# Four raw weight buffers, weight sums two weights sooner and gate rows spread out in a decoder layer on one core

## The chip, the core and the metric

One core of a Trainium2 chip runs the whole kernel. The metric is the device time of one execution in microseconds; of several executions the median counts. Names of engines: TensorE (PE in the profile) multiplies, VectorE (DVE) adds and evicts, ScalarE (ACT) copies and applies functions, GpSimd (POOL) takes part of the elementwise work, SyncE (SP) issues most of the loads and stores.

## The reference

One layer of a hybrid decoder for 2048 prompt tokens and 32 sample tokens, all in float32: a norm, one input projection, a recurrent cell with exponential gates (mLSTM) beside a short convolution, an output projection, a gated feed-forward network (FFN) and an embedding that is gated per token. Cut to what matters here:

```python
a = rmsnorm(x, g_mix)
u = a @ w_in                      # q, k, v, gates, output gate, B, C, h
h = mlstm_chunkwise(q, k, v, i, f, C0, n0, m0)
x = x + concat(sigmoid(o) * headnorm(h), B * conv3(C * h)) @ w_out
f = rmsnorm(x, g_ffn)
x = x + (silu(f @ w_gate) * (f @ w_up)) @ w_down
x = x + sigmoid(x @ w_pg) * rmsnorm(pe @ w_ple, g_ple)
```

## The kernel before

The tokens go through in three groups of 704 (the last one holds the 32 sample tokens), two blocks of 352 each. A product in float32 is made of three matmuls, high by high, low by high and high by low parts (L605 to L607). The projections are done by Strassen's scheme in Winograd's form: for 256 columns of weights (a *pair*) there are seven products P1 to P7, each of twelve matmuls. The stages of a group are: twelve pairs of the input projection with the gates' columns, the output projection (out 0 and out 1 interleaved as a *duo*, then out 2 and out 3), the embedding's projection, the FFN (gate 0 and up 0 as a duo, then a pair gate p and a pair up p for p = 1 to 10, with a down projection between the two of every odd p), and four pairs of the last gate.

**Weights.** Each product needs one *entry*: a 128x512 operand of weights split into a high and a low part. Entries lie in a ring of five (`wring`, `RING`). SP loads the raw weights of a pair, 1 MB, into one of two buffers `wraw` (L1084), where load r waits until the low parts of load r-2 are made. In group 0, VectorE forms the four sums that the scheme needs from the raw quarters: S1 = A21 + A22 (L1775), S2 = S1 - A11 (L1783), S3 = A11 - A21 (L1787) and S4 = A12 - S2 (L1791). ScalarE makes the high part of each entry (L1298), GpSimd the low part (L2694), and SP stores both to `weight_parts` in DRAM (L1092). Groups 1 and 2 load those parts again and need no sums. Where two pairs are interleaved in a duo, S2 is formed in place over S1 and so waits until GpSimd has made the low part of S1; S4 is written over A11 and waits for A11's low part.

**Order of VectorE's work.** It is written out by hand. After each product's evictions one call of `ahead()` forms the sum, if there is one, that entry number e needs, and e runs ahead of the products by a constant: before the groups start, `AHEAD + 1` = 5 calls are made, so sums are five entries ahead of TensorE.

**Evictions.** In a pair the products P6 (L1855) and the one of L1862 write the intermediate sums `t` and `u`, L1828 to L1853 and L1871 the others; in a duo P6 is L1912, P2 is L1934 and the rest L1898 to L1927. Operands are split by `qhi` (ScalarE, L1316) and `qlo` (VectorE, L1801).

**Gates.** Between the evictions of the input projection, VectorE works on rows of 704 tokens for the gates, in steps s (one per product): `gate_bias` at s = 7, `row_masks` at 8, `gate_logs` at 11, `gate_scans` (L2082 to L2086) at 13, `gate_weights` (L2105 to L2116) at 15 and `gate_parts` at 17.

**Around the embedding.** `embedding` (VectorE) adds the last row sums of the output projection, calls `ahead()` three times, makes `means` of squares (L2374), from which GpSimd makes the roots, and then forms the normed operands (`f_normed`, L2384) for the FFN. In the FFN, `hidden_low` (L2433) makes low parts of the hidden layer.

Of the kernel before, what the change touches and what calls it, by code (L numbers as in the profile page):

```python
# [7 lines left out]
F32 = mybir.dt.float32  # L8
# [3 lines left out]
P = 128  # L12
# [21 lines left out]
COL_H = COL_C + 512  # L34
RING = 5
AHEAD = 4
SPARE_PAIRS = {3: 0, 5: 4, 7: 8, 9: 12}
SPARE_SUMS = ("S1", "S3", "S2", "S4")
# [128 lines left out]
def build(nc, x_prompt, x_sample, p_prompt, p_sample, state_C, state_n, state_m, state_conv, g_mix, w_in,  # L167
# [36 lines left out]
    w0 = R0 + 8 * SLOT  # L204
    wraw = [at(f"wraw{p}", [P, 2048], F32, w0 + p * 8192) for p in range(2)]
    spare_raw = at("spare_raw", [P, 2048], F32, w0 + 20480 + RING * 4096 + 5632)
# [78 lines left out]
    y_sums = keep("y_sums", [P, 3, 2])  # L285
    y_roots = keep("y_roots", [P, 3])
    assert cursor[0] <= nc.sbuf_usable_end, (cursor[0], nc.sbuf_usable_end)
    y_end = [at(f"y_end{p}", [P, D], F32, R0 + p * 4096) for p in range(3)]
# [27 lines left out]
    end, duo_raws = {}, []  # L316
    n_sums, n_prepared, n_landed = [0], [0], [0, 0]
    n_kept, n_loads, kept_as = [0], [0], {}
    weight_parts = nc.dram_tensor("weight_parts", (5 * 42, P, 1024), F32, kind="Internal").ap()

    def add_raw(pieces):

        r = len(raws)
        raws.append(pieces)
        end[r] = 0
        n_landed[r % 2] += 16 * len(pieces)
        raw_landed.append(n_landed[r % 2])
        return r, wraw[r % 2]

# [174 lines left out]
    with ExitStack() as ctx:  # L504
        bank = [ctx.enter_context(nc.psum_tensor(f"bank{b}", [P, 512], F32)) for b in range(8)]

        def sem(name):
# [3 lines left out]
            sem(n) for n in ("gains_in", "consts_in", "consts_made", "eps_made"))  # L511
        landed = [sem("landed_even"), sem("landed_odd")]
        parts_kept, parts_loaded = [sem(f"parts_kept{j}") for j in range(6)], [sem(f"parts_loaded{j}") for j in range(6)]
# [558 lines left out]
        def _(sp):  # L1072
            n_raw = [0]

            def raw():

                r = n_raw[0]
                n_raw[0] += 1
                if r >= len(raws):
                    return  # L1080
                if r >= 2:
                    sp.wait_ge(lo_done, raw_end[r - 2])
                for where, src in raws[r]:
                    sp.dma_start(wraw[r % 2][:, where].rearrange("p (k n) -> p k n", k=src.shape[1]), src)\  # L1084
                        .then_inc(landed[r % 2], 16)

# [179 lines left out]
        def _(act):  # L1266
# [8 lines left out]
            def one_ahead():  # L1275
# [17 lines left out]
                if w.first:  # L1293
                    act.wait_ge(landed[w.raw % 2], raw_landed[w.raw])
                if w.total:
# [437 lines left out]
        def _(dve):  # L1733
# [31 lines left out]
            def one_ahead():  # L1765
# [5 lines left out]
                for name, r, v, where, turn, first, second in sums_at.get(e, ()):  # L1771
                    if name == "S1":
                        dve.wait_ge(landed[r % 2], raw_landed[r])
                        wait_buffer(first)
# [294 lines left out]
            def gate_logs(q):  # L2069
# [31 lines left out]

            def gate_weights(q):
                T, TP = q.T, q.TP
                dve.wait_ge(parts_clear, NTILE * (q.n + 1))
                link(nc.vector.tensor_tensor(R1[0:NH, 0:T], B[0:NH, 0:T], M[0:NH, 0:T], sub))  # L2105
                link(nc.vector.tensor_tensor(CS[0:NH, 0:T], G[0:NH, 0:T], B[0:NH, 0:T], sub))
                whole = TP // P * P
                spans = [(0, whole, P, 0)]
# [154 lines left out]
            def in_after(q):  # L2263
                def after(s):
# [67 lines left out]
            def out_corner(q, i):  # L2332
                def corner(c, b):
                    if (c, b) == (0, 0) and i in (0, 2):
                        dve.wait_ge(reload0 if i == 0 else reload1, 16 * (q.n + 1))
                return corner
# [255 lines left out]
            in_part(q, "T2")  # L2592
            for e in range(AHEAD + 1):
                ahead()
# [291 lines left out]
```

## Time and profile before

| | us |
|---|---|
| median of 3 executions | 2596.02 (2595.84 to 2604.43) |
| the profiled execution, whole | 2602.42 |
| its span in the trace | 2600.5 |
| busy in the span: TensorE | 2474.7 (95%) |
| VectorE | 1488.8 (57%) |
| GpSimd | 1015.0 (39%) |
| ScalarE | 905.7 (35%) |

The span is divided as follows: group 0 to about 970 us, group 1 to about 1800, group 2 to the end. An idle time is shown in brackets behind the instruction that ended it, with what released that instruction. In rows of the DMA queues (SPq) the second number is the time that the queue took to issue, not the time to landing. `x2` behind a row means that two instructions were merged, and the duration is that of both.

### The profile page before, as it was taken

The numbers are of one execution on the slowest core, as the hardware profiler recorded it, in microseconds if no ns is written. First come the engines' busy times: TensorE is split into PE (matmuls) and PEld (weight loads), VectorE is DVE, ScalarE is ACT, GpSimd is POOL, SyncE is SP. The second block draws the span as 40 slices with busy tenths as digits, with TensorE's granted clock in tenths as the row PEclk, the third lists the DMA queues.
The fourth block names the chain that finished last, engine by engine and source line by source line (L and its number), as shares of the span: only waits on it lengthen the run. The fifth ranks groups of instructions, "written<-read, shape, count | busy, mean of one in ns | idle before, by whom it ended". The sixth has DMA issues, their size and how long they took to land.

```text
span 2600.5 us, 41074 instructions
## 1 busy us (share of the span) xinstructions
PE 2474.7 (95%) x15829; PEld 2413.1 (93%) x15829; DVE 1488.8 (57%) x2305; ACT 905.7 (35%) x1688; POOL 1015.0 (39%) x784
## 2 busy tenths in 40 slices
PE   7898888999999999999999999999999999999998
PEld 7888778999999998999999999998899999999997
DVE  8667977666555683476543333468357654333355
ACT  5344443343334543334322121354134431212133
POOL 6555645576666341222322122333122232322233
PEclk9999989999999999999999999999999999999999
DMA  6556545586666746575555545575657555564545
GB/s 210 195 189 226 209 141 190 179 283 217 211 218 229 235 148 213 169 251 167 182 165 200 175 147 173 178 235 171 190 184 250 175 181 173 192 206 158 172 145 172
DMA packets 285044, 501.02 MB, mean 193 GB/s; under 512 B 18427, under 2 KB 182612, under 8 KB 284342
## 3 DMA queue, kind: packets, MB, share of 16 engines
q1 hardware_dynamic: 212182, 273.59, 31.2%
q10 hardware_dynamic: 72672, 224.82, 26.3%
q8 instruction: 129, 2.11, 0.3%
q14 instruction: 61, 0.50, 0.1%
HBM read 374.70 MB, written 123.65 MB: 192 GB/s over the span
## 4 chain that ended last, share of the span: by engine, by line
PE 71%; DVE 7%; DMA 6%; issue 3%; POOL 2%; ACT 1%; DVEq 0%; ACTq 0%; POOLq 0%; SPq 0%
PE bank L605 23%; PE bank L607 22%; PE bank L606 22%; DMA wring<-weight_parts 3%; POOL wring L2694 2%; DVE qlo L1801 1%; DMA weight_parts<-wring 1%; DMA xs<-x_prompt 1%; PE bank L729 1%; PE bank L740 1%; PE bank L795 0%; DMA wraw<-w_gate 0%; PE bank L805 0%; DVE ess L2416 0%; DVE hid L2433 0%
## 5 line engine op out<-in xcount | busy, mean ns | idle before, releaser
L2694 POOL TENSOR_TENSOR wring<-wraw,wring 128x512 fp32r<-128x512 f32 x531 | 777.0, 1472 | 1245.5 <-ACT wring L1298 1243.5
L605 PE MATMUL bank<-qhi,wring 128*128 128x352 f32 (+1 forms) x3588 | 1170.9, 326 | 77.1 <-DVE u L1912 14.5
L607 PE MATMUL bank<-qhi,wring 128*128 128x352 f32 (+1 forms) x3588 | 1154.5, 322 | 0.0
L606 PE MATMUL bank<-qlo,wring 128*128 128x352 f32 (+1 forms) x3588 | 1152.7, 321 | 0.0
L605 PEld LDWEIGHTS bank<-qhi,wring 128*128 128x128 f32 x3588 | 681.7, 190 | 102.6 <-issue 85.7
L606 PEld LDWEIGHTS bank<-qlo,wring 128*128 128x128 f32 x3588 | 681.3, 190 | 0.0
L607 PEld LDWEIGHTS bank<-qhi,wring 128*128 128x128 f32 x3588 | 678.9, 189 | 0.0
L1298 ACT ACTIVATE wring<-wraw 128x512 fp32r<-128x512 f32 x531 | 331.2, 628 | 724.8 <-PE bank L607 547.4
L605 PE MATMUL bank<-hid,wring 128*128 128x352 f32 (+1 forms) x1056 | 341.1, 323 | 11.7 <-DVE wide L2499 7.2
L607 PE MATMUL bank<-hid,wring 128*128 128x352 f32 (+1 forms) x1056 | 339.8, 322 | 0.0
L606 PE MATMUL bank<-hid,wring 128*128 128x352 f32 (+1 forms) x1056 | 338.9, 321 | 0.0
L2499 DVE TENSOR_TENSOR wide<-wide,bank 128x352 f32<-128x352 f32 (+1 forms) x288 | 147.9, 514 | 295.2 <-PE bank L607 295.2
L605 PEld LDWEIGHTS bank<-hid,wring 128*128 128x128 f32 x1056 | 200.0, 189 | 15.9 <-issue 12.2
L606 PEld LDWEIGHTS bank<-hid,wring 128*128 128x128 f32 x1056 | 200.6, 190 | 0.0
L607 PEld LDWEIGHTS bank<-hid,wring 128*128 128x128 f32 x1056 | 199.7, 189 | 0.0
L1862 DVE TENSOR_TENSOR u<-t,bank 128x352 f32<-128x352 f32 (+1 forms) x84 | 43.1, 514 | 182.3 <-PE bank L607 182.3
L2694 POOL TENSOR_TENSOR wring<-s,wring 128x512 fp32r<-128x512 f32 x74 | 110.8, 1509 | 66.8 <-ACT wring L1298 66.8
L1855 DVE TENSOR_TENSOR u<-t,bank 128x352 f32<-128x352 f32 (+1 forms) x87 | 44.5, 512 | 134.2 <-PE bank L607 105.7
L1580 ACT ACTIVATE hid<-sl 128x704 fp32r<-128x704 f32 (+3 forms) x69 | 52.1, 755 | 187.3 <-DVE sl L1833 181.5
L2433 DVE TENSOR_TENSOR hid<-sl,hid 128x704 fp32r<-128x704 f32 (+3 forms) x69 | 103.9, 1517 | 10.8 <-ACT hid L1580 9.6
L1327 ACT ACTIVATE t<-bank 128x352 f32<-128x352 f32 (+1 forms) x123 | 56.2, 457 | 133.8 <-PE bank L607 133.7
L1298 ACT ACTIVATE wring<-s 128x512 fp32r<-128x512 f32 x74 | 45.6, 628 | 91.6 <-PE bank L607 52.9
(316 smaller groups left out, 2345.9 us busy)
## 6 DMA issues: line engine op xcount, KB each, us to landing
wring<-weight_parts ACTq DMA_DIRECT2D x418, 512.0 KB, 4.6
weight_parts<-wring SPq DMA_DIRECT2D x201, 512.0 KB, 3.9
wraw<-w_down SPq DMA_DIRECT2D x33, 1024.0 KB, 7.3
wraw<-w_in SPq DMA_DIRECT2D x14, 1024.0 KB, 6.9
wraw<-w_gate SPq DMA_DIRECT2D x11, 1024.0 KB, 6.0
wraw<-w_up SPq DMA_DIRECT2D x11, 1024.0 KB, 5.8
wraw<-w_in SPq DMA_DIRECT2D x44, 256.0 KB, 5.2
wraw<-w_gate SPq DMA_DIRECT2D x44, 256.0 KB, 4.2
```

The costliest lines, as they stand in the source:

```text
L605: nc.tensor.matmul(o, hi, mh, start=begins, stop=False, skip_group_check=True)
L606: nc.tensor.matmul(o, hi, ml, start=False, stop=False, skip_group_check=True)
L607: return nc.tensor.matmul(o, lo, mh, start=False, stop=ends, skip_group_check=True)
L729: last = nc.tensor.transpose(bank[bk][0:n, c * P:(c + 1) * P], q.X[:, m * 4 + c, t0:t0 + n], ident[:, :])
L1298: nc.scalar.activation(whi[e % RING][:, :].rearrange("p (k n) -> p k n", k=k), w.src, ACT.Copy).then_inc(hi_done, 1)
L1327: nc.scalar.activation(t1[n % 2][:, 0:q.N], bank[a][:, 0:q.N], ACT.Copy).then_inc(free[a], 1)
L1580: nc.scalar.activation(hid[:, 0, x, blk], sl[:, c, blk], ACT.Copy).then_inc(h_hi, 1)
L1855: nc.vector.tensor_tensor(w2, t, c, add).then_inc(fc, 1)
L1862: nc.vector.tensor_tensor(w3, w2 if first else t, d, add).then_inc(fd, 1)
L2433: nc.vector.tensor_tensor(hid[:, 1, x, blk], sl[:, c, blk], hid[:, 0, x, blk], sub).then_inc(h_lo, 1)
L2499: last = nc.vector.tensor_tensor(x, x, bank[bk][:, 0:q.N], add)
L2694: nc.gpsimd.tensor_tensor(wlo[e % RING][:, :].rearrange(v, k=k), w.src, whi[e % RING][:, :].rearrange(v, k=k), ALU.subtract).then_inc(lo_d ...
```

## The change

Four things are edited. (1) `wraw` has four buffers (`RAW_RING`), two of them in memory that the DMA scratch (now 256 bytes) no longer takes; SP's load r waits for the low parts of load r-4, and at the start four loads go out without a wait. (2) VectorE's `ahead()` runs seven entries ahead (`SUMS_AHEAD`), in place of five, by two more calls before the first group. (3) The gates' rows are spread over six steps: `gate_sums` at s = 12, `gate_scans` at 13, `sample_scans` at 14, `gate_differences` at 15, `gate_weights` at 16 and `gate_parts` at 17 as before. (4) In `embedding` one of the three calls of `ahead()` stays ahead of the means, one comes ahead of each half of `f_normed`. Also, the wait for the second half of the reloaded input moves to a later eviction. TensorE's instructions stay in their order; on ScalarE and GpSimd only the buffer's name in an instruction changes.

```diff
+RAW_RING = 4
+DMA_SCRATCH = 256
 AHEAD = 4
+SUMS_AHEAD = AHEAD + 3
...
-                if r >= 2:
-                    sp.wait_ge(lo_done, raw_end[r - 2])
+                if r >= RAW_RING:
+                    sp.wait_ge(lo_done, raw_end[r - RAW_RING])
...
                 for r in range(RAWS):
-                    if (q.n, r) not in ((0, 0), (0, 1)):
-                        raw()
+                    raw()
...
+            def gate_sums(q):
+                T = q.T
+                link(nc.vector.tensor_tensor_scan(B[0:NH, 0:T], W[0:NH, 0:T], LF[0:NH, 0:T], 0.0, mul, add))
+
             def gate_scans(q):
-                T, TP, n = q.T, q.TP, q.nch
-                link(nc.vector.tensor_tensor_scan(B[0:NH, 0:T], W[0:NH, 0:T], LF[0:NH, 0:T], 0.0, mul, add))
+                TP, n = q.TP, q.nch
...
+                    if s == 12:
+                        gate_sums(q)
                     if s == 13:
                         gate_scans(q)
+                    if s == 14 and q.sample:
+                        sample_scans(q)
                     if s == 15:
-                        if q.sample:
-                            sample_scans(q)
+                        gate_differences(q)
+                    if s == 16:
                         gate_weights(q)
...
             def embedding(q):
                 res_add(q, 3)
-                for k in range(3):
-                    ahead()
+                ahead()
                 mean_squares(q, "res", 5, res_mean, 2 * (q.n + 1))
+                ahead()
                 f_normed(q, 0, 0, R45).then_inc(src_ready, 1)
+                ahead()
                 link(f_normed(q, 0, 1, mixq))
...
-            for e in range(AHEAD + 1):
+            for e in range(SUMS_AHEAD):
                 ahead()
```

Lines after are those before plus 4 in the first part of the file and plus 16 or 17 behind it. Three places of VectorE's order in group 0 show how the sums move. First, the end of the input projection, ahead of the duo of out 0 and out 1 (the raw buffers of their weights are `wraw_69` and `wraw_68` before, `wraw_141` and `wraw_142` after). Before:

```order
L1855 TENSOR_TENSOR u_111<-t_1_110,bank 128x352
L1775 TENSOR_TENSOR s_71<-wraw_69 128x512
L1801 TENSOR_TENSOR qlo<-wide_50,qhi 128x1408
L1775 TENSOR_TENSOR s_72<-wraw_68 128x512
L1862 TENSOR_TENSOR u_112<-t_1_110,bank 128x352
L1831 TENSOR_TENSOR u_112<-u_112,bank 128x352
L1833 TENSOR_TENSOR wide_50<-wide_50,u_112 128x352
```

After:

```order
L1779 TENSOR_TENSOR s_69<-wraw_141 128x512
L1779 TENSOR_TENSOR s_70<-wraw_142 128x512
L1859 TENSOR_TENSOR u_109<-t_1_108,bank 128x352
L1805 TENSOR_TENSOR qlo<-wide_50,qhi 128x1408
L1866 TENSOR_TENSOR u_110<-t_1_108,bank 128x352
L1835 TENSOR_TENSOR u_110<-u_110,bank 128x352
L1837 TENSOR_TENSOR wide_50<-wide_50,u_110 128x352
```

Both sums S1 of the two weights stand ahead of the eviction of P6 (L1855, now L1859) and no longer between it and the next one (L1862, now L1866). Second, the embedding, with the waits of each instruction (`lo_done` is GpSimd's count of low parts, `s_71` and `s_72` hold S1 and then S2 of gate 0 and up 0). Before:

```order
L1775 TENSOR_TENSOR s_72<-wraw_69 128x512 [waits sums,lo_done,landed_odd]
L2374 TENSOR_SCALAR means<-bank 128x5 [waits full5]
L2375 TENSOR_SCALAR means<-bank 64x1
L2384 SCALAR_TENSOR_TENSOR R_59<-wide_49,gains,bank 128x352 [waits res_mean,full3]
L2384 SCALAR_TENSOR_TENSOR R_59<-wide_49,gains,bank 128x352 x3
L2384 SCALAR_TENSOR_TENSOR mixq<-wide_49,gains,bank 128x352 [waits full4]
L2384 SCALAR_TENSOR_TENSOR mixq<-wide_49,gains,bank 128x352 x3
```

After:

```order
L2390 TENSOR_SCALAR means<-bank 128x5 [waits full5]
L2391 TENSOR_SCALAR means<-bank 64x1
L1787 TENSOR_TENSOR s_69<-s_69,wraw_142 128x512 [waits res_mean,sums,lo_done]
L2400 SCALAR_TENSOR_TENSOR R_59<-wide_49,gains,bank 128x352 [waits full3]
L2400 SCALAR_TENSOR_TENSOR R_59<-wide_49,gains,bank 128x352 x3
L1787 TENSOR_TENSOR s_70<-s_70,wraw_142 128x512 [waits sums,lo_done]
L2400 SCALAR_TENSOR_TENSOR mixq<-wide_49,gains,bank 128x352 [waits full4]
L2400 SCALAR_TENSOR_TENSOR mixq<-wide_49,gains,bank 128x352 x3
```

The sums S1 have gone into the output projection, and the sums S2 stand ahead of the two halves of `f_normed`, each with a wait for `lo_done`. Third, the FFN at an even p, where the hidden layer's low parts are followed by the first evictions of the next pair. Before:

```order
L1831 TENSOR_TENSOR u_111<-u_111,bank 128x352
L1833 TENSOR_TENSOR sl<-sl,u_111 128x352
L2433 TENSOR_TENSOR hid<-sl,hid 128x704 x2
L1791 TENSOR_TENSOR wraw_69<-wraw_69,s_72 128x4x128
L1855 TENSOR_TENSOR u_111<-t_0_109,bank 128x352
L1775 TENSOR_TENSOR s_71<-wraw_68 128x512
L1783 TENSOR_TENSOR s_72<-s_71,wraw_68 128x512
L1862 TENSOR_TENSOR u_112<-t_0_109,bank 128x352
```

After:

```order
L1795 TENSOR_TENSOR wraw_143<-wraw_143,s_70 128x4x128
L1835 TENSOR_TENSOR u_109<-u_109,bank 128x352
L1837 TENSOR_TENSOR sl<-sl,u_109 128x352
L2450 TENSOR_TENSOR hid<-sl,hid 128x704
L1779 TENSOR_TENSOR s_69<-wraw_140 128x512
L2450 TENSOR_TENSOR hid<-sl,hid 128x704
L1787 TENSOR_TENSOR s_70<-s_69,wraw_140 128x512
L1859 TENSOR_TENSOR u_109<-t_0_107,bank 128x352
```

S4 has moved ahead of the pair's last evictions, S1 between the two low parts, and S2 ahead of the next pair's P6.

## Rows read from the trace of the kernel before

**Rows 1.** The page's busy times, then stretches: engines' busy us, granted clock, DMA.

```profile
PE 2474.7 (95%) x15829; PEld 2413.1 (93%) x15829; DVE 1488.8 (57%) x2305; ACT 905.7 (35%) x1688; POOL 1015.0 (39%) x784
core 0: us, PE busy (x) PEld busy (x) DVE busy (x) ACT busy (x) POOL busy (x), PEclk, DMA share, GB/s
250.00:260.00 10.00, 7.47 (x32) 7.50 (x33) 7.29 (x10) 4.84 (x6) 3.57 (x2) 0.61 0.66 196
345.00:379.00 34.00, 25.21 (x152) 23.70 (x151) 33.48 (x33) 20.41 (x30) 17.16 (x11) 0.97 0.23 93
```

**Rows 2.** Who TensorE waited for, 250 to 430 us: total, times, longest.

```profile
PE bank L605 <- DVE u L1912: 13.8, 2, 8.8
PE bank L605 <- DVE u L1862: 7.3, 1, 7.3
...
PE bank L605 <- DVE u L1855: 3.7, 1, 3.7
```

**Rows 3.** Who VectorE waited for, 240 to 400 us, the raw weights.

```profile
DVE s L1775 <- DMA wraw<-w_out: 8.9, 2, 7.5
...
DVE s L1775 <- DMA wraw<-w_gate: 2.8, 2, 1.5
```

**Rows 4.** Timeline of SP's queue, 225 to 252 us: start, time to issue, what.

```profile
230.13 15.09 SPq L1092 DMA_DIRECT2D weight_parts<-wring  x5
245.26 0.43 SPq L1084 DMA_DIRECT2D wraw<-w_out  x1
```

**Rows 5.** Timeline of TensorE: start, us, instruction, [idle before <- releaser].

```profile
82.40 0.63 PE L605 MATMUL bank<-qhi,wring 128*128 128x352 f32 x1 [6.81 <-DVE wide L1828]
...
252.53 0.63 PE L605 MATMUL bank<-qhi,wring 128*128 128x352 f32 x1 [7.31 <-DVE u L1862]
```

**Rows 6.** Who TensorE waited for, 90 to 245 us.

```profile
PE bank L605 <- DVE u L1855: 1.5, 1, 1.5
```

**Rows 7.** Timeline of VectorE around the output duo.

```profile
251.26 0.69 DVE L1775 TENSOR_TENSOR s<-wraw 128x512 f32<-128x512 f32 x1 [7.53 <-DMA wraw<-w_out]
...
260.22 1.77 DVE L1783 TENSOR_TENSOR s<-s,wraw 128x512 f32<-128x512 f32 x1 [1.19 <-POOL wring L2694]
...
284.93 0.94 DVE L1912 TENSOR_TENSOR u<-t,bank 128x352 f32<-128x352 f32 x2
```

**Rows 8.** Timeline of VectorE around the embedding and the FFN's duo.

```profile
345.04 2.06 DVE L2384 SCALAR_TENSOR_TENSOR R<-wide,gains,bank 128x352 f32<-128x352 f32 x4 [5.12 <-PE bank L740]
347.06 2.06 DVE L2384 SCALAR_TENSOR_TENSOR mixq<-wide,gains,bank 128x352 f32<-128x352 f32 x4
...
352.48 1.78 DVE L1783 TENSOR_TENSOR s<-s,wraw 128x512 f32<-128x512 f32 x1
...
362.74 0.68 DVE L1783 TENSOR_TENSOR s<-s,wraw 128x512 f32<-128x512 f32 x1
...
378.87 0.51 DVE L1912 TENSOR_TENSOR u<-t,bank 128x352 f32<-128x352 f32 x1
```

**Rows 9.** Timeline of GpSimd in the same stretch.

```profile
345.45 1.28 POOL L2694 TENSOR_TENSOR wring<-s,wring 128x512 fp32r<-128x512 f32 x1 [3.79 <-ACT wring L1298]
351.85 1.87 POOL L2694 TENSOR_TENSOR wring<-s,wring 128x512 fp32r<-128x512 f32 x1 [5.12 <-ACT wring L1298]
```

**Rows 10.** Who TensorE waited for, 430 to 820 us.

```profile
PE bank L605 <- DVE u L1855: 7.8, 9, 1.6
```

**Rows 11.** Timeline of VectorE at an even pair of the FFN.

```profile
538.28 0.52 DVE L1831 TENSOR_TENSOR u<-u,bank 128x352 f32<-128x352 f32 x1 [0.30 <-PE bank L607]
...
539.44 3.88 DVE L2433 TENSOR_TENSOR hid<-sl,hid 128x704 fp32r<-128x704 f32 x2
543.24 0.68 DVE L1791 TENSOR_TENSOR wraw<-wraw,s 128x512 f32<-128x512 f32 x1
543.84 0.51 DVE L1855 TENSOR_TENSOR u<-t,bank 128x352 f32<-128x352 f32 x1
```

**Rows 12.** Timeline of GpSimd at the same pair.

```profile
539.09 3.48 POOL L2694 TENSOR_TENSOR wring<-wraw,wring 128x512 fp32r<-128x512 f32 x2
546.25 2.53 POOL L2694 TENSOR_TENSOR wring<-wraw,wring 128x512 fp32r<-128x512 f32 x2 [3.68 <-ACT wring L1298]
```

More of the change, by code:

```diff
@@ L204, in build @@
     w0 = R0 + 8 * SLOT
-    wraw = [at(f"wraw{p}", [P, 2048], F32, w0 + p * 8192) for p in range(2)]
     spare_raw = at("spare_raw", [P, 2048], F32, w0 + 20480 + RING * 4096 + 5632)
@@ L286, in build @@
     y_roots = keep("y_roots", [P, 3])
+    wraw = [at(f"wraw{p}", [P, 2048], F32, w0 + p * 8192) for p in range(2)]
+    wraw += [at(f"wraw{p}", [P, 2048], F32, cursor[0] + (p - 2) * 8192) for p in range(2, RAW_RING)]
+    cursor[0] += 8192 * (RAW_RING - 2)
     assert cursor[0] <= nc.sbuf_usable_end, (cursor[0], nc.sbuf_usable_end)
@@ L316, in build @@
     end, duo_raws = {}, []
-    n_sums, n_prepared, n_landed = [0], [0], [0, 0]
+    n_sums, n_prepared, n_landed = [0], [0], [0] * RAW_RING
     n_kept, n_loads, kept_as = [0], [0], {}
@@ L325, in add_raw @@
         end[r] = 0
-        n_landed[r % 2] += 16 * len(pieces)
-        raw_landed.append(n_landed[r % 2])
-        return r, wraw[r % 2]
+        n_landed[r % RAW_RING] += 16 * len(pieces)
+        raw_landed.append(n_landed[r % RAW_RING])
+        return r, wraw[r % RAW_RING]
     def add_entry(r, src, total=0, first=False):
@@ L511, in build @@
             sem(n) for n in ("gains_in", "consts_in", "consts_made", "eps_made"))
-        landed = [sem("landed_even"), sem("landed_odd")]
+        landed = [sem(f"landed{p}") for p in range(RAW_RING)]
         parts_kept, parts_loaded = [sem(f"parts_kept{j}") for j in range(6)], [sem(f"parts_loaded{j}") for j in range(6)]
@@ L1080, in raw @@
                     return
-                if r >= 2:
-                    sp.wait_ge(lo_done, raw_end[r - 2])
+                if r >= RAW_RING:
+                    sp.wait_ge(lo_done, raw_end[r - RAW_RING])
                 for where, src in raws[r]:
-                    sp.dma_start(wraw[r % 2][:, where].rearrange("p (k n) -> p k n", k=src.shape[1]), src)\
-                        .then_inc(landed[r % 2], 16)
+                    sp.dma_start(wraw[r % RAW_RING][:, where].rearrange("p (k n) -> p k n", k=src.shape[1]), src)\
+                        .then_inc(landed[r % RAW_RING], 16)
             def keep_parts(which, names=None):
@@ L1293, in one_ahead @@
                 if w.first:
-                    act.wait_ge(landed[w.raw % 2], raw_landed[w.raw])
+                    act.wait_ge(landed[w.raw % RAW_RING], raw_landed[w.raw])
                 if w.total:
@@ L1772, in one_ahead @@
                     if name == "S1":
-                        dve.wait_ge(landed[r % 2], raw_landed[r])
+                        dve.wait_ge(landed[r % RAW_RING], raw_landed[r])
                         wait_buffer(first)
@@ L2100, in sample_scans, with gate_differences @@
                 link(nc.vector.tensor_copy(m_out[:, :], M[0:NH, TP + NT_S - 1:T:NT_S]))
-            def gate_weights(q):
-                T, TP = q.T, q.TP
+            def gate_differences(q):
+                T = q.T
                 dve.wait_ge(parts_clear, NTILE * (q.n + 1))
@@ L2106, in gate_weights @@
                 link(nc.vector.tensor_tensor(CS[0:NH, 0:T], G[0:NH, 0:T], B[0:NH, 0:T], sub))
+            def gate_weights(q):
+                T, TP = q.T, q.TP
                 whole = TP // P * P
@@ L2333, in corner @@
                 def corner(c, b):
-                    if (c, b) == (0, 0) and i in (0, 2):
-                        dve.wait_ge(reload0 if i == 0 else reload1, 16 * (q.n + 1))
+                    if (i, c, b) == (0, 0, 0):
+                        dve.wait_ge(reload0, 16 * (q.n + 1))
+                    if (i, c, b) == (2, 1, 1):
+                        dve.wait_ge(reload1, 16 * (q.n + 1))
                 return corner
@@ L2873 @@
     from concourse.bass_utils import run_bass_kernel_spmd
-    nc = bacc.Bacc("TRN2", target_bir_lowering=False, num_devices=1)
+    nc = bacc.Bacc("TRN2", target_bir_lowering=False, num_devices=1, dynamic_dma_scratch_size=DMA_SCRATCH)
     arrays, args = {}, []
```

## The prediction

> **What bounds the kernel now.** I read the page's busy table first: TensorE is busy 2474.7 of 2600.5 us [rows 1], so a change can win about 126 us at most, and this change moves no matmul. Then I asked who ends TensorE's waits. After 970 us no sums of weights run on VectorE (groups 1 and 2 reload stored parts), so only group 0 counts. There the waits on VectorE stand in two places. In the output projection's duo and in the FFN's first duo TensorE waits 13.8 us in two pieces for L1912, the eviction of P6, 7.3 us for L1862 and 3.7 us for L1855 [rows 2]. At the start it waits 6.81 us for L1828 [rows 5]. The reader should ask in each place whether VectorE waits as well, or works all the time. It does both. It waits 8.9 us for raw weights of w_out and 2.8 us for those of w_gate [rows 3], because SP issues the second w_out load behind 15.09 us of stores, at 245.26 [rows 4]. But between 345 and 379 us VectorE is busy for 33.48 of 34.00 us [rows 1]; there only less work, or the same work at another time, can help. The change gives earlier loads, earlier sums and another order of the same sums. It does not take one sum away.
>
> **Raw loads, four buffers.** SP's queue stands still; the load that goes out at each of its places is the one two further on. The second w_out load then goes out before the 15.09 us of stores instead of behind them [rows 4], so the 7.53 us that VectorE stood idle ahead of S1 [rows 7] is gone. That idle time ends at 251.26 and TensorE's 7.31 us ends at 252.53 through L1862 [rows 5]: one wait behind the other. From there to L1912 at 284.93 VectorE has a chain of some 33 us, idle for 1.19 us of it [rows 7]. It is the same chain afterwards except that one S1 of 0.69 us has left it and its S2 stands earlier, so that it may meet the wait for GpSimd's lo (1.19 us now, and L1862's place cannot move further than TensorE's own products let it). I take 7.53 + 0.69 less 0.7: **-7.5 us**. Ends: -11 (the waits of 1.19 and the lower clock after TensorE's stall, 0.61 granted between 250 and 260 [rows 1], come back too) and -4 (S2 waits for the lo of S1).
>
> In the rest of the output projection two more waits for raw weights vanish, 1.4 (8.9 less 7.5) for w_out and 1.2 for w_gate (2.8 less 1.5) [rows 3]. Two sums of the next weight are drawn in as well, where VectorE waits for TensorE. I take **-3 us**, between 0 (TensorE does not wait there for them) and -4.
>
> **Gates' row work.** It is cut into six steps rather than three, with the same instructions. Its end, seen by TensorE, is the 6.81 us wait for L1828 [rows 5]. VectorE has the whole of this work before that eviction either way, and one sum more, since it is two weights further ahead: 0.68 to 1.78 us, the shortest and longest sum in rows [rows 8, 9]. I take **+1.2 us**, from -2 (the pieces leave room for evictions that TensorE waits for) to +4. Later in this stage TensorE waits 1.5 us for L1855 [rows 6] and shorter for others; sums that were done sooner free about as much as that one wait: **-1.5 us**, -4 to +1. Groups 1 and 2 do the same row work without sums: 0.
>
> **Three sums around the embedding.** Before, S2 and the next S1 and S2 stand so: two S1 ahead of the means, S2 after the first low part (352.48) and the next S2 at 362.74 [rows 8]. After, S2 stands ahead of f_normed's first half and the other S2 ahead of its second half. S2 is formed in place over S1, so it waits until GpSimd has made the lo part of S1. That ran at 345.45 for 1.28 us, until 346.73, and f_normed's first half ran at 345.04 [rows 8, 9]: S2 of 0.68 us puts it at 347.4. The second lo ran at 351.85 [rows 9], behind ScalarE's high part, which itself needs f_normed's first half; alone it lasts 1.28 us, so until about 353.1, and the second half of f_normed, 347.06 before [rows 8], starts at 353.8. It ends with its 2.06 us at 355.9. Before, VectorE stood at 354.2 (352.48 + 1.78, a little overlapped) with the same work done plus one subtraction and a low part of 1.62 us each, and with one S2 of 0.68 still to come. So it is later by 355.9 - 354.2 + 3.24 - 0.68 = 4.3 us, and L1912 at 378.87 [rows 8] with it, as VectorE is without a pause in between. In exchange the two sums of the next weight leave the stretch between L1912 and the next L1855, and the 1.54 us wait for w_gate (half of [rows 3]'s last row) with them: -3.5 us of its 3.7 us stall [rows 2]. Net **+1 us**; ends -5 (the waits find their lo parts already there, because all before is some 10 us sooner and ScalarE is less tied) and +5 (nothing is regained).
>
> By the Trainium skill, "SBUF — State Buffer", section Who interferes with whom, VectorE with two inputs in SBUF and a reading GpSimd instruction hold one port pair by turns, the later one blocked to the end of the other. The rows agree: the same 128x512 sum took 0.68 us at 362.74 and 1.78 us at 352.48, while GpSimd's 351.85 op took 1.87 instead of 1.28 [rows 8, 9]. By that rule a sum that moves beside GpSimd's work costs 1.1 us more and one that moves away costs as much less; the sum of all terms would shift by a few us either way, inside the range.
>
> **The FFN's pairs of group 0.** TensorE waits nine times, 7.8 us in all, for L1855 [rows 10]. At the even pairs (five of them) VectorE runs the two low parts of the hidden layer (3.88 us, from 539.44), S4 (0.68) and then L1855 at 543.84, which TensorE is waiting for [rows 11]. After, S4 stands ahead of the last eviction, S1 between the low parts, and S2 ahead of L1855. S4's place had 0.30 us idle [rows 11], so 0.38 of it stays ahead; S1 and S2 add 1.36 and S4 leaves: 0.38 + 1.36 - 0.68 = 1.06 us a pair if nothing interferes. S1 then lies at about 541.4, beside GpSimd's two ops of 3.48 us from 539.09 [rows 12], where a sum may take 1.78: 2.2 us. I take 1.5 between them, x5: **+7.5 us**, from 0 (TensorE has slack there) to +13 (2.2 each and GpSimd's lo parts late by it). At the odd pairs the order around L1855 stays: 0.
>
> **The sum.** -7.5 - 3 + 1.2 - 1.5 + 1 + 7.5 = -2.3 us. The profiled execution took 2602.42 us, which is 6.4 above the median of 2596.02 (its span is 2600.5). Taken from the median the forecast is 2593.7, **2594 us**: the loads' gain is given back by sums that now stand ahead of evictions.
>
> **Rivals.** First, *the sums hide*. The waits for lo parts don't bite, and at the even pairs S1 and S2 fall on slack. Then the gains are left, with -5 for the FFN's duo and 0 for the pairs: -7.5 - 3 + 1.2 - 1.5 - 5 = -15.8, or 2580 us. For it speaks that TensorE's nine waits in the pairs are short, 0.9 us each; against it that L1855 ends all nine [rows 10], so that VectorE is the late one there.
>
> Second, *the sums ahead of the evictions decide*: slower. At the even pairs each sum goes beside GpSimd's op at 1.78 us and the embedding's second S2 waits as worked out, +13 and +5, with only -4 in the output duo and -1 beyond: +13, or 2609 us. It decides from about 2 us a pair. For it speaks the op of 3.48 us in GpSimd at just that place [rows 12]; against it that GpSimd is idle for 3.68 us behind it [rows 12].
>
> Third, *the loads are not what VectorE lacks*. Where S1 no longer waits for the raw weight, its S2 and S4 wait for GpSimd's lo instead (1.19 us before one of them [rows 7]), and the chain to L1912 ends where it did; the rest sums to about +5: 2601 us.
>
> **How the numbers follow.** Chances: the forecast (within 13 us of the median) 0.58; the loads are not what it lacks 0.10 (also within them); the sums hide 0.20; the evictions decide 0.12. That gives faster 0.20, same 0.68, slower 0.12. A change of 0.5%, 13 us, is about what a measurement of this kernel can tell from no change. The runs before spread from 2595.84 to 2604.43. The terms' half widths (3.5, 2, 3, 2.5, 5, 5) add up in squares to some 9 us, and a few us of spread between runs come on top; with the first rival's 2580 inside, 2579 to 2605 holds it 8 times in 10.
>
> **What would show it.** In the trace after: no wait of S1 for w_out or w_gate left; the P6 eviction of the output duo some 7 us sooner; S2 in the embedding preceded by a wait for GpSimd's lo, and TensorE's wait for the FFN duo's P6 as long as before or longer; TensorE's stalls ahead of L1855's readers at the five even pairs 1.5 us longer each than before; groups 1 and 2 within 1 us. It is wrong if those stalls don't grow, or if the stall in the output duo stays under another name.

## The result and the profile after

The changed kernel is slower: 2612.21 us median (2611.68 to 2615.78), beside 2597.86 us for the kernel before in runs of the same time, ratio 1.0058 with a 95% interval of 1.0038 to 1.0079. The prediction was 2594 us, a gain of 2 us, with 2579 to 2605 as its range; the time lies outside and on the other side. Its slow rival gave 2609 us. That is near, but the time was lost in another place than that rival named.

The profiled execution took 2615.78 us, with a span of 2613.8, 13.3 us above [rows 1]'s kernel. The page's busy times and, of the next two views, who TensorE waited for from 250 to 440 us and who VectorE waited for from 240 to 420 us (total, times, longest):

```profile
PE 2484.8 (95%) x15829; PEld 2423.0 (93%) x15829; DVE 1501.0 (57%) x2305; ACT 909.2 (35%) x1688; POOL 1010.3 (39%) x784
```

```profile
PE bank L610 <- DVE u L1916: 12.5, 2, 8.1
...
PE bank L610 <- DVE wide L1875: 4.3, 1, 4.3
...
PE bank L610 <- DVE t L1835: 3.5, 1, 3.5
...
PE bank L610 <- DVE u L1859: 1.4, 1, 1.4
```

```profile
DVE s L1787 <- POOL wring L2711: 12.3, 3, 5.2
```

The loads did what they should. No S1 waits for w_out or w_gate any more [rows 3], and TensorE's 7.3 us for the eviction of L1862 [rows 2] is gone. In its place stand a new wait of TensorE for L1875, 4.3 us, and one for L1835 that has grown to 3.5 us (1.21 before, at 236.76). VectorE waits 12.3 us for GpSimd's low parts. Of these, 5.2 us stand where it waited 5.12 us for the roots of the means before [rows 8], and 1.2 us were there before too [rows 7], so some 6 us are new.

To find where time went, I took TensorE's stalls in order of time and subtracted those of before. The stalls of after that carry this (start, us, instruction, idle before and releaser):

```profile
54.12 0.45 PE L875 MATMUL bank<-R,ident 8*4 8x352 f32 x1 [3.86 <-DVEq L2062]
...
86.22 0.63 PE L610 MATMUL bank<-qhi,wring 128*128 128x352 f32 x1 [5.13 <-DVE wide L1832]
...
158.28 0.63 PE L610 MATMUL bank<-qhi,wring 128*128 128x352 f32 x1 [5.11 <-DVE u L1859]
...
250.10 0.63 PE L610 MATMUL bank<-qhi,wring 128*128 128x352 f32 x1 [3.47 <-DVE t L1835]
...
269.35 0.40 PE L610 MATMUL bank<-qhi,wring 128*128 128x352 f32 x1 [4.32 <-DVE wide L1875]
...
295.79 0.63 PE L610 MATMUL bank<-qhi,wring 128*128 128x352 f32 x1 [8.05 <-DVE u L1916]
...
896.96 1.20 PE L723 MATMUL bank<-ident,xs 128*128 128x128 f32 x8 [2.60 <-DMA xs<-x_prompt]
```

The same instructions stand before at 82.40 [rows 5], 150.09 (that one is the 1.5 us of [rows 6]), 236.76 and 285.58, where TensorE had its 8.8 us for L1912 [rows 2]. The account, in us, from one landmark to the next, is this:

| stretch of the span, up to | before | after | late at its end | added in it | the prediction's term |
|---|---|---|---|---|---|
| gates' rows, L1828 | 82.40 | 86.22 | +3.8 | +3.8 | +1.2 |
| input projection, t of its last pair | 236.76 | 250.10 | +13.3 | +9.5 | -1.5 |
| output duo, L1912 | 285.58 | 295.79 | +10.2 | -3.1 | -7.5 |
| rest of the output projection | 334.82 | 344.33 | +9.5 | -0.7 | -3 |
| embedding and FFN duo | 418.72 | 429.13 | +10.4 | +0.9 | +1 |
| FFN's pairs | 803.73 | 815.11 | +11.4 | +1.0 | +7.5 |
| last gate's pairs | 919.19 | 934.63 | +15.4 | +4.0 | 0 |
| groups 1 and 2 | 2600.5 | 2613.8 | +13.3 | -2.1 | 0 |

Nearly all of it is gone by 250 us, and 9.5 us of it in the stretch for which the prediction expected a small gain. The two differences of 4.0 and -2.1 at the end vary between runs: the last gate's pairs took 116.2 and 116.8 us in experiments 9 and 10, which have the changed kernel's order there, against 119.5 here, and groups 1 and 2 took 1675 to 1682 us over the runs below.

**The input projection.** Around 158 us VectorE's timeline shows sums that stand in the way, and GpSimd's beside them:

```profile
148.49 1.78 DVE L1779 TENSOR_TENSOR s<-wraw 128x512 f32<-128x512 f32 x1
...
154.21 1.19 DVE L1755 TENSOR_SCALAR tails<-zbuf 128x2 f32<-128x2 f32 x1
155.43 1.54 DVE L2223 TENSOR_SCALAR wide<-zbuf,gains 128x704 f32<-128x704 f32 x1
157.01 0.69 DVE L1787 TENSOR_TENSOR s<-s,wraw 128x512 f32<-128x512 f32 x1
157.62 0.51 DVE L1859 TENSOR_TENSOR u<-t,bank 128x352 f32<-128x352 f32 x1
```

```profile
152.88 3.71 POOL L2711 TENSOR_TENSOR wring<-wraw,wring 128x512 fp32r<-128x512 f32 x3
```

Before, VectorE and then GpSimd had this:

```profile
147.99 0.17 DVE L1751 TENSOR_SCALAR tails<-zbuf 128x2 f32<-128x2 f32 x1
148.19 0.58 DVE L2213 TENSOR_SCALAR wide<-zbuf,gains 128x704 f32<-128x704 f32 x1
```

```profile
150.33 3.29 POOL L2694 TENSOR_TENSOR wring<-wraw,wring 128x512 fp32r<-128x512 f32 x2 [2.40 <-ACT wring L1298]
```

No sum stood just ahead of the state's update, and the two operations of the convolution (tails and the scaled row) ran in GpSimd's idle time. Now the S1 at 148.49 adds 1.78 us, and the two operations take 1.98 us more, with GpSimd's ops from 152.88 to 156.6 lying on them. Together that is 3.8 us, and TensorE's stall has grown by 3.65. That the overlap makes the two slower is read from these rows; no run isolates it. Towards the end of the stage it happens again. This is VectorE, then GpSimd:

```profile
245.16 4.24 DVE L2249 TENSOR_TENSOR wide<-wide,wide 128x1152 f32<-128x1152 f32 x1
249.43 0.52 DVE L1835 TENSOR_TENSOR t<-t,bank 128x352 f32<-128x352 f32 x1
...
267.04 1.73 DVE L1787 TENSOR_TENSOR s<-s,wraw 128x512 f32<-128x512 f32 x1 [3.31 <-POOL wring L2711]
268.69 0.51 DVE L1875 TENSOR_TENSOR wide<-wide,bank 128x352 f32<-128x352 f32 x1
```

```profile
244.42 1.29 POOL L2711 TENSOR_TENSOR wring<-s,wring 128x512 fp32r<-128x512 f32 x1
245.69 2.49 POOL L2711 TENSOR_TENSOR wring<-wraw,wring 128x512 fp32r<-128x512 f32 x2
...
265.74 2.48 POOL L2711 TENSOR_TENSOR wring<-s,wring 128x512 fp32r<-128x512 f32 x2 [4.39 <-ACT wring L1302]
```

Before, the same product and the GpSimd op beside it were these:

```profile
233.69 1.76 DVE L2239 TENSOR_TENSOR wide<-wide,wide 128x1152 f32<-128x1152 f32 x1
```

```profile
232.96 1.27 POOL L2694 TENSOR_TENSOR wring<-s,wring 128x512 fp32r<-128x512 f32 x1
```

The product of two tiles took 1.76 us before and takes 4.24 now: it starts 0.74 us into three low parts that follow one another without a gap until 248.2. In both kernels it ends 1.22 us after GpSimd does. By the Trainium skill, "SBUF — State Buffer", section Who interferes with whom, VectorE with two inputs in SBUF waits for a GpSimd instruction that reads SBUF and holds their shared port pair; these rows fit that.

The two stalls that grew, by 3.65 and 2.26 us, are 5.9 of the 9.5 us. The rest is not idle time. For the whole stretch, before and then after, and for two pieces of it after, these rows give the length, TensorE's busy time, the granted clock, the DMA share and GB/s:

```profile
82.40:236.76 154.36, 148.36 (x1008) 0.98 0.56 197
```

```profile
86.22:250.10 163.88, 151.99 (x1009) 0.96 0.54 191
155.00:160.00 5.00, 1.72 (x6) 0.71 0.74 211
160.00:165.00 5.00, 5.00 (x28) 0.61 0.63 214
```

TensorE was idle for 11.9 us in place of 6.0, and busy for 3.6 us more with the same matmuls. Around the 5.11 us stall at 158 part of the time was granted the lower of the clock's two levels, 1.2 of 2.4 GHz; before, every 5 us from 90 to 245 us had 1.00. The longer stalls need not be the only reason: experiment 2, with stalls as before, has 150.44 us there and 0.97. Over the whole span 10.0 of the 13.3 us are busy time of TensorE.

**The output duo.** The row at 267.04 is the wait that took the place of the load. S2 now stands two evictions earlier, ahead of L1875; the low part of S1 that it needs starts at 265.74, because ScalarE made the high part of S1 only at 265.05, behind a high part of an operand for which VectorE's own row at 262.11 had to end:

```profile
263.76 1.38 ACT L1320 ACTIVATE qhi<-wide 128x1408 fp32r<-128x1408 f32 x1 [3.79 <-DVE wide L2341]
265.05 1.13 ACT L1302 ACTIVATE wring<-s 128x512 fp32r<-128x512 f32 x2
```

So VectorE waits for ScalarE and GpSimd, which have just waited for VectorE, and the eviction that TensorE needs stands behind. Before, S2 stood after that operand's low part and waited 1.19 us [rows 7].

**The embedding** came out at the size worked out, by two misses that offset. VectorE around it, after:

```profile
349.39 0.14 DVE L2391 TENSOR_SCALAR means<-bank 64x1 f32<-64x1 f32 x1
354.75 0.69 DVE L1787 TENSOR_TENSOR s<-s,wraw 128x512 f32<-128x512 f32 x1 [5.22 <-POOL wring L2711]
355.36 2.05 DVE L2400 SCALAR_TENSOR_TENSOR R<-wide,gains,bank 128x352 f32<-128x352 f32 x4
361.16 0.69 DVE L1787 TENSOR_TENSOR s<-s,wraw 128x512 f32<-128x512 f32 x1 [3.75 <-POOL wring L2711]
361.77 2.05 DVE L2400 SCALAR_TENSOR_TENSOR mixq<-wide,gains,bank 128x352 f32<-128x352 f32 x4
...
392.54 0.51 DVE L1916 TENSOR_TENSOR u<-t,bank 128x352 f32<-128x352 f32 x1
```

From the second means row to L1916 it is 43.15 us. Before, that row was `339.78 0.14 DVE L2375 TENSOR_SCALAR means<-bank 64x1 f32<-64x1 f32 x1` and L1912 came at 378.87 [rows 8], 39.09 us: +4.1, where the prediction had 4.3. But the second half of f_normed starts 12.4 us behind the means, not the 14.0 of the prediction's times (353.8 less 339.78), and from its end at 363.82 to L1916 VectorE needs 28.7 us, where the prediction's sum gives 27.2.

**The FFN's pairs** got longer by 1.0 us, not 7.5, though the sums stand where they were expected:

```profile
549.10 1.78 DVE L1795 TENSOR_TENSOR wraw<-wraw,s 128x512 f32<-128x512 f32 x1
550.81 0.51 DVE L1835 TENSOR_TENSOR u<-u,bank 128x352 f32<-128x352 f32 x1
...
552.34 0.88 DVE L2450 TENSOR_TENSOR hid<-sl,hid 128x704 fp32r<-128x704 f32 x1
553.14 0.68 DVE L1779 TENSOR_TENSOR s<-wraw 128x512 f32<-128x512 f32 x1
553.74 0.88 DVE L2450 TENSOR_TENSOR hid<-sl,hid 128x704 fp32r<-128x704 f32 x1
554.55 0.68 DVE L1787 TENSOR_TENSOR s<-s,wraw 128x512 f32<-128x512 f32 x1
555.15 0.51 DVE L1859 TENSOR_TENSOR u<-t,bank 128x352 f32<-128x352 f32 x1
```

The two low parts took 3.88 us [rows 11] and take 0.88 each now. Before, they ran beside GpSimd's 3.48 us [rows 12]; now GpSimd is done before 552.1, its last op being the row `550.61 1.42` of its timeline. The 1.4 us of two sums are paid out of these 2.1 us: from the pair's last eviction (550.81, 538.28 before) to L1859 it is 4.34 us in place of 5.56. What is lost lies in S4, which takes 1.78 us ahead of that eviction. In all, TensorE's stalls at the five even pairs grew by 0.45 us each (from 0.53 to 0.98 at the pair shown), 2.2 us together, and those at the odd pairs shrank.

### The profile page after: what moved, and what is told of

Its sections match the earlier page's. It is cut to its first block, busy times and chain, and to the rows that moved or that the text cites. A ratio compares the mean times of both kernels' runs of the same rounds, so it can differ in the third digit from the quotient of the medians.

```text
span 2613.8 us, 41070 instructions
## 1 busy us (share of the span) xinstructions
PE 2484.8 (95%) x15829; PEld 2423.0 (93%) x15829; DVE 1501.0 (57%) x2305; ACT 909.2 (35%) x1688; POOL 1010.3 (39%) x784
## 4 chain that ended last, share of the span: by engine, by line
PE 71%; DVE 8%; DMA 3%; issue 3%; ACT 1%; POOL 0%; DVEq 0%; ACTq 0%; POOLq 0%
PE bank L610 23%; PE bank L612 22%; PE bank L611 22%; DMA wring<-weight_parts 2%; DVE qlo L1805 1%; DMA xs<-x_prompt 1%; PE bank L734 1%; DVE hid L2450 1%; DVE s L1779 1%; DVE ess L2433 1%; DVE wraw L1795 1%; PE bank L800 0%; DVE sl L1837 0%; PE bank L745 0%; PE bank L810 0%
## 5 line engine op out<-in xcount | busy, mean ns | idle before, releaser
L1866 DVE TENSOR_TENSOR u<-t,bank 128x352 f32<-128x352 f32 (+1 forms) x84 | 43.2, 514 | 199.3 <-PE bank L612 199.3
L1859 DVE TENSOR_TENSOR u<-t,bank 128x352 f32<-128x352 f32 (+1 forms) x87 | 44.5, 511 | 110.6 <-PE bank L612 101.0
L2450 DVE TENSOR_TENSOR hid<-sl,hid 128x704 fp32r<-128x704 f32 (+3 forms) x69 | 84.8, 1233 | 8.7 <-ACT hid L1584 7.2
```

Of the source, the lines that this page charges most:

```text
L1859: nc.vector.tensor_tensor(w2, t, c, add).then_inc(fc, 1)
L1866: nc.vector.tensor_tensor(w3, w2 if first else t, d, add).then_inc(fd, 1)
L2450: nc.vector.tensor_tensor(hid[:, 1, x, blk], sl[:, c, blk], hid[:, 0, x, blk], sub).then_inc(h_lo, 1)
```

## The experiments

Theory 1: the buffers help, and the time is lost by sums that stand too early on VectorE, in two forms: two more sums ahead of evictions in the input projection, and in-place S2 ahead of work that TensorE waits for. Rivals: the early loads cost DMA time; the spread of the gates' rows delays evictions; VectorE is late by its own work, and the waits only show it. All ratios are to the kernel before on the same chip, with 95% intervals; the changed kernel has 1.0058.

**1. The four raw buffers alone.** All else is as before.

```diff
-SUMS_AHEAD = AHEAD + 3
+SUMS_AHEAD = AHEAD + 1
...
-                    if s == 12:
+                    if s == 13:
                         gate_sums(q)
-                    if s == 13:
                         gate_scans(q)
...
                         gate_differences(q)
-                    if s == 16:
                         gate_weights(q)
...
-                ahead()
+                for k in range(3):
+                    ahead()
                 mean_squares(q, "res", 5, res_mean, 2 * (q.n + 1))
-                ahead()
                 f_normed(q, 0, 0, R45).then_inc(src_ready, 1)
-                ahead()
```

> Of the change, only the four raw buffers (sums five entries ahead, gates' rows and embedding as before). Theory 1 (the loss comes from sums that stand too early: in-place S2 that waits for GpSimd's low part, and two more sums ahead of the gates' rows): the 7.5 us wait for w_out goes and no new wait comes, so faster than before, 2587 to 2594 us, ratio 0.996 to 0.999. Rival (the early loads themselves cost, in DMA time taken from x loads and stores): no faster than before, 2600 us or more. Rival 3 of the prediction (the low part is what is late in the output duo, not the load): about the same as before, 2597 us.

Measured: 2593.14 us, ratio 0.9973 (0.9962 to 0.9984). Faster, as theory 1 has it, so the loads by themselves are no cause of the loss. Who TensorE waited for, 240 to 290 us:

```profile
PE bank L610 <- DVE u L1916: 8.8, 1, 8.8
PE bank L610 <- DVE u L1835: 1.9, 1, 1.9
PE bank L610 <- DVE u L1866: 1.0, 1, 1.0
```

The 7.3 us [rows 2] have become 1.0, and TensorE is past the duo's 8.8 us at 280.34 instead of 285.58. That is 5.2 us, of the 7.5 expected; the rest returns as the 1.9 us behind the S2 that waits for its low part.

**2. Buffers and the spread of the gates' rows.** As 1, but the six steps of the gates' rows stay as in the change.

```diff
-SUMS_AHEAD = AHEAD + 3
+SUMS_AHEAD = AHEAD + 1
...
-                ahead()
+                for k in range(3):
+                    ahead()
                 mean_squares(q, "res", 5, res_mean, 2 * (q.n + 1))
-                ahead()
                 f_normed(q, 0, 0, R45).then_inc(src_ready, 1)
-                ahead()
```

> Four raw buffers and the gates' rows spread over six steps; sums five entries ahead and the embedding as before. Theory 1: the spread costs nothing without the extra sums, within 3 us of the kernel with four buffers alone. Rival (the spread by itself delays evictions at the start): 4 us or more slower than that one, with TensorE's stall for the eviction behind the gates' rows longer than 6.8 us.

Measured: 2590.66 us, 0.9965 (0.9952 to 0.9977). That is within the error of experiment 1, and the stall for L1832 is 6.2 us. The spread costs nothing.

**3. Both S2 of the embedding late.** The whole change, with these calls moved:

```diff
                 mean_squares(q, "res", 5, res_mean, 2 * (q.n + 1))
-                ahead()
                 f_normed(q, 0, 0, R45).then_inc(src_ready, 1)
-                ahead()
...
                 dve.sem_inc(free[4], 1)
+                ahead()
                 t_sums(q, "ffn", 5)
+                ahead()
```

> The whole change, but around the embedding both S2 stand as late as before the change (the first behind the first low part, the second behind the last half of f_normed) instead of ahead of the two halves of f_normed. Theory 1: VectorE's waits for GpSimd's low part there go, L1916 of the FFN's duo comes 4 us sooner, total 2605 to 2609 us. Rival (the embedding's order costs nothing, it is all in the input and output projections): 2611 to 2614 us.

Measured: 2604.59 us, 1.0022 (1.0011 to 1.0033). From the stall for the output duo's P6 to that for the FFN duo's P6, TensorE needs 92.7 us (293.70 to 386.43) against 97.4 in the changed kernel (295.79 to 393.20): 4.7 us, near the 4 expected. The ratio has come down by more, 0.36% or 9 us. The rest can't be put down to the edit: TensorE is 2.1 us earlier already at 293.70, and took 1.8 us less in the last gate's pairs and 2.7 us less in groups 1 and 2 in the profiled executions, and in all three places the two kernels have the same order.

**4. The gates' rows as before.** The whole change but this.

```diff
-                    if s == 12:
+                    if s == 13:
                         gate_sums(q)
-                    if s == 13:
                         gate_scans(q)
...
                         gate_differences(q)
-                    if s == 16:
                         gate_weights(q)
```

> The whole change, but the gates' rows in three steps as before. Theory 1: the loss up to 160 us stays (it comes from sums, not from the spread): 2609 to 2615 us. Rival (the spread is what costs at the start): 2604 us or less.

Measured: 2610.5 us, 1.0041 (1.0027 to 1.0056). TensorE's stalls at 53 and 157 us are 3.84 and 5.04 us, as in the changed kernel, and from its stall at 30 us to that for L1832 it needs 55.3 us in both (29.92 to 85.22, 30.95 to 86.22). With experiment 2 this settles it: the spread is not the cause.

**5. Seven ahead in the FFN's pairs alone.** As experiment 2, with two calls more ahead of the first pair:

```diff
+                if not q.n:
+                    ahead()
+                    ahead()
                 for p in range(1, FFP):
```

> Four raw buffers and the spread gates' rows, sums five entries ahead as before up to the FFN's first duo, and two more sums drawn in between that duo and the first pair, so that sums run seven entries ahead in the FFN's pairs alone. Prediction's term (+1.5 us at five even pairs): 7 us slower than the kernel with buffers and gates alone (2590.7), so about 2598. Theory 1 (the sums' cost lies in the input and output projections; the order at the FFN's pairs is neutral): within 3 us of it, 2588 to 2594.

Measured: 2593.67 us, 0.9974 (0.9959 to 0.9988). By the ratios that is 2 us above experiment 2, inside both intervals, not 7. TensorE waited in the pairs for L1859 9.0 us in 11 waits, against 8.0 in nine in experiment 2, and the stalls at the five even pairs are those of the changed kernel, 0.45 us longer each than before. The prediction's term has the right sign and a third of its size.

**6. S2 in a tile of its own.** The whole change, with three raw buffers to make room; the cut shows the line that gives S2 its tile.

```diff
-                first, second = ((s1, s1), (s2, s2))[m] if two else (s1, s2)
+                first, second = ((s1, s3), (s2, s4))[m] if two else (s1, s2)
```

> The whole change, but in the duos S2 has a tile of its own instead of being formed in place over S1 (three raw buffers, to make room), so S2 no longer waits for GpSimd's low part of S1. Theory 1: VectorE's 12.3 us of waits for GpSimd's low parts go, L1875 in the input projection and f_normed come sooner, total 6 to 10 us under the changed kernel: 2602 to 2607 us. Rival (VectorE is late there by its own work, and the wait only shows it): 2610 to 2614 us. If three buffers are too few, waits for w_out or w_gate are back in the trace.

Measured: 2607.53 us, 1.0030 (1.0016 to 1.0044). VectorE has no wait for GpSimd's low part left from 240 to 420 us and one of 0.8 us for w_up. In the output duo TensorE gains 1.9 us only (from 250.10 to 295.79 it took 45.69 us, from 248.47 to 292.30 43.83), as the 4.3 us for L1875 became 3.3 for the next eviction; from there to the FFN duo's P6 it gains 4.1 us (93.3 against 97.4). So the waits cost some 6 us, the low end of what was expected and as much as was new of them; the edit takes a raw buffer away as well, so this is not the tile alone. That the rest is VectorE's own lateness is argued and not shown.

**7. x tiles ahead of the raw loads.** As experiment 2, with the next group's x loads put first in SP's queue.

```diff
                 for r in range(RAWS):
+                    if q.n < 2 and r in (51, 52, 53):
+                        next_tiles(supers[q.n + 1], {51: (0, 1), 52: (2, 3), 53: (4, 5)}[r])
                     raw()
...
```

> Four raw buffers and the spread gates' rows (sums five ahead, embedding as before), and the loads of the next group's x tiles go out on SP's queue ahead of the raw load at the same place instead of behind it. Theory (the early raw loads of w_in delay x by a place in the queue): the wait of TensorE for xs (0.8 us there, 2.6 in the changed kernel) goes, 1 to 3 us faster than 2590.7. Rival (x tiles wait for something else): the same.

Measured: 2595.4 us, 0.9988 (0.9974 to 1.0002). Not faster. TensorE's wait for xs is still there, 2.0 us in one piece, where the kernel before had none in that stretch. With four raw buffers it lies between none (experiment 9) or 0.3 us (experiment 10) and 2.7 us (experiment 1), so neither the buffers by themselves nor this order of the queue decides it. What delays x there stays open.

**8. and 12. Towards a better version.** Experiment 8 is three raw buffers, own tiles for S2, spread gates' rows, x tiles first, sums five ahead and the embedding as before. The cut shows what both share. Experiment 12 is the same without x tiles first.

```diff
-RAW_RING = 4
+RAW_RING = 3
...
-SUMS_AHEAD = AHEAD + 3
+SUMS_AHEAD = AHEAD + 1
...
-                first, second = ((s1, s1), (s2, s2))[m] if two else (s1, s2)
+                first, second = ((s1, s3), (s2, s4))[m] if two else (s1, s2)
```

> Three raw buffers, spread gates' rows, sums five ahead, x tiles first, and S2 of the duos in a tile of its own. Theory 1: one wait of 1.2 us for GpSimd's low part less in the output duo, 1 to 2 us under the kernel without own tiles; a version that may beat both, 2585 to 2590 us. Rival (three buffers load too late): waits for w_out back, 2592 us or more.

> A version that may beat both: three raw buffers, spread gates' rows, S2 of the duos in a tile of its own, sums five ahead and the embedding as before the change. Theory 1: no wait for w_out, none for GpSimd's low part, no sum ahead of evictions that was not there: 2585 to 2592 us, ratio 0.994 to 0.998. Rival (what is won in group 0 is lost to loads later): 2596 us or more.

Measured: 2595.82 us, 0.9981 (0.9965 to 0.9997), and 2593.23 us, 0.9968 (0.9955 to 0.9980). Both beat the kernel before and the changed one, but neither beats experiment 2. Experiment 8 missed what was expected by 6 us, though no wait for w_out is back; experiment 12 came out within the ratio expected. The wait for GpSimd's low part is gone in both, and with sums five ahead it was only 1.2 us; with a raw buffer less at the same time, what the tile alone is worth is not shown.

**9. The two sums drawn in behind the gates' rows.** The whole change, but the start draws five sums, and step 18 of the first group two more.

```diff
-SUMS_AHEAD = AHEAD + 3
+SUMS_AHEAD = AHEAD + 1
...
+                    if s == 18 and not q.n:
+                        ahead()
+                        ahead()
```

> The whole change, but the two extra sums are drawn in behind the gates' rows (step 18) instead of at the start, so that sums run five ahead through the gates' rows and seven ahead from there. Theory 1 with its first part at the gates' rows: the 3.9 us stall at 54 us goes, TensorE gets past 86 us 3 to 4 us sooner, the loss between 130 and 250 us (some 9 us) stays: 2606 to 2610 us. Rival (all of the loss in the input projection comes from the start): 2598 to 2602 us.

Measured: 2607.8 us, 1.0034 (1.0022 to 1.0047). TensorE's stalls:

```profile
53.92 0.40 PE L610 MATMUL bank<-qhi,wring 128*128 128x352 f32 x1 [0.75 <-issue]
...
83.34 0.63 PE L610 MATMUL bank<-qhi,wring 128*128 128x352 f32 x1 [6.23 <-DVE wide L1832]
...
155.13 0.63 PE L610 MATMUL bank<-qhi,wring 128*128 128x352 f32 x1 [5.10 <-DVE u L1859]
```

The stall of 3.86 us at 54 is back to 0.75 and TensorE passes the gates' rows 2.9 us sooner; the 5.1 us at 155 stay. So 3 us of the loss come from the two sums drawn ahead of the gates' bias, and the larger part from sums later in the stage.

**10. The two sums drawn in behind the input projection.**

```diff
-SUMS_AHEAD = AHEAD + 3
+SUMS_AHEAD = AHEAD + 1
...
+                if not q.n:
+                    ahead()
+                    ahead()
                 dve.wait_ge(gated, 6 * q.n + 6)
                 t_sums(q, "out", 5)
```

> The whole change, but the two extra sums are drawn in at the end of the input projection, behind its last evictions; sums run seven ahead from the output duo on. Theory 1: all 13 us that TensorE is late by 250 us go, the S2 that waited ahead of L1875 stands behind it, and only the embedding's waits stay: 2596 to 2601 us. Rival (the duo and the embedding are what costs, the input projection's loss would be made up there): 2606 us or more.

Measured: 2598.36 us, 0.9999 (0.9990 to 1.0008), within what theory 1 gives and far from the rival. TensorE:

```profile
246.44 0.40 PE L610 MATMUL bank<-qhi,wring 128*128 128x352 f32 x1 [0.78 <-DVE u L1866]
...
280.43 0.63 PE L610 MATMUL bank<-qhi,wring 128*128 128x352 f32 x1 [8.04 <-DVE u L1916]
```

It passes the output duo at 280.43, 15.4 us sooner than in the changed kernel and 5.2 sooner than before. On the way to the FFN duo's P6 4 us of that are lost again (98.0 us from here, 94.0 before), and the kernel ends level with the one before. This is the whole loss against the kernel before, removed by moving two calls; the gain of the buffers alone (experiment 1) is still spent.

## Why the prediction was wrong

**What bounds the kernel: right in part.** Group 0 and VectorE decide, and loads were one cause of VectorE's waits. The prediction looked at the waits after 240 us and took the stretch before as nearly free, since TensorE's waits there were few and short. That was the mistake: few short waits were no sign of slack. TensorE waited 1.46 us for L1855 at 150.09 before, so VectorE was late there already, and the longest wait of that stretch was not this one, as the prediction read it, but 2.0 us for L2159.

**Raw loads, -7.5 and -3: right mechanism, sized too high.** Alone they give 7 us (experiment 1), with 5.2 in the duo. In the whole change the two stretches give 3.1 and 0.7, since S2, drawn two entries ahead, waits for its low part in front of L1875. The prediction named this wait and let it cost only what it spared.

**Gates, +1.2: too low.** 3.8 us at the landmark, 2.9 of it by two sums ahead of the gates' bias (experiment 9); about 1 us is a later start, at the x loads, which differs between runs. The spread itself cost nothing, as predicted.

**Input projection, -1.5: the step that failed.** It added 9.5 us. "Sums that were done sooner free about as much as that one wait" overlooked that a sum is done sooner only by standing ahead of something else: drawing sums two entries ahead shifts every later sum of the stage by two products, in front of other evictions and rows, and shifts GpSimd's low parts with them. The new neighbours cost 3.65 us at one stall and 2.3 at another, and 3.6 us more are TensorE's matmuls at a lower granted clock. The prediction had the collisions of VectorE with GpSimd in view but let them shift its sum by "a few us either way"; in front of these two stalls they lengthened VectorE's rows by 1.98 and 2.48 us. The range of that term ended at +1. Experiment 10 shows that the stage loses nothing (154.45 us, 154.36 before) once the two sums come behind it.

**Embedding, +1: right in size, in part by luck.** The later L1912 (+4.1 for 4.3) and the gain behind it both came (TensorE's stall for L1855 went from 3.69 to 1.44 us, and the net is +0.9). But the waits were some 1.6 us shorter than worked out and VectorE's work behind them 1.5 us longer, and TensorE's wait for the FFN duo's P6, which was to last as long as before or longer, went from 5.00 to 4.41. Experiments 3 and 6 confirm the waits as the cause of the lateness, at 4 to 5 us.

**FFN's pairs, +7.5: sized too high.** +1.0 was measured, 2 us when done alone (experiment 5, within the noise). The sums were placed as assumed and the stalls at the even pairs grew, by 0.45 us each in place of 1.5, as the low parts of the hidden layer became 2.1 us shorter with GpSimd's ops off them. The prediction let GpSimd stay where it was while it moved what GpSimd waits for. In the width of the range this term, 0 to +13, went in with 5 where its half width is 6.5; with that the root is some 10 us, not 9.

**Last gate and groups 1 and 2, 0: not met.** 4.0 us in the last gate, with a 2.6 us wait for x, and -2.1 behind it, where within 1 us was expected. Other runs with the same order have 116.2 us in the last gate, near the 115.5 before, so these are in good part differences between executions; what delays x is open (experiment 7).

The slow rival had a total of 2609 us and put it on the FFN's pairs and the embedding, so that its nearness is luck; the sums ahead of evictions did decide, but in the input projection.

## What to carry to other kernels

Running a helper engine further ahead does not only move work earlier; it re-pairs every sum with another eviction for the rest of the stage, so go through the whole order of that engine, also through the stretches where few waits show. A result that is formed in place over an operand ties the helper to whoever still reads that operand: drawn earlier, it turns slack into a wait. Ask the same of a second engine that feeds from the first: when its work moves, so do the collisions, in both directions. And count more than the idle time of a longer stall: here 5.9 us of it came with 3.6 us of matmuls at a lower granted clock.

## What the runs showed of the hardware

I had not expected that a collision between VectorE and GpSimd can more than double one instruction: 1.76 to 4.24 us for the same 128x1152 product, when three GpSimd ops followed each other without a gap; both times it ended 1.22 us after GpSimd. The other way round, a low part of 128x704 went from 1.94 us (the mean of two beside GpSimd's ops) to 0.88.
